# VectorE's order within a step of a tiled convolution: products first, projection copy last

## The diff under test

In VectorE's loop over the steps, the block that builds the diagonal matrices and copies the projection moves from before the Silu and norm products to after them. No instruction and no wait is added or dropped, and the other engines' programs are as they were. The copy of a k block that TensorE has turned (`kst`, L960) still comes first.

```diff
--- before.py
+++ after.py
@@ -966,16 +966,6 @@
                     for t in range(2):
                         dve.wait_ge(m_ss, 3 * t + 3)
                         dve.tensor_scalar(mb[t][:], mt[t][:], mss[:, t, 2:3], None, ALU.mult).then_inc(m_hb, 1)
-                if s < NBC:
-                    ct, tb = b_tile(s)
-                    p, o = ct % 2, tb * 512
-                    if tb == 0:
-                        if ct >= 2:
-                            dve.wait_ge(b_cv, (ct - 1) * NB)
-                        dve.tensor_tensor(dg[p][:], c.identb[:].unsqueeze(1).to_broadcast([128, 5, 128]),
-                                          cwt[:, ct, :].unsqueeze(2).to_broadcast([128, 5, 128]), ALU.mult).then_inc(b_dg, 1)
-                    dve.wait_ge(b_mm, s + 1)
-                    dve.tensor_copy(preb[p][:, 2 + o:2 + o + 512], ps[:, s % 2, :]).then_inc(b_pre, 1)
                 m, e = s - 6, s - 9
                 if 0 <= m < NQK and m % 2 == 0:
                     dve.wait_ge(b_sg, 3 * (m // 2) + 3)
@@ -990,6 +980,16 @@
                     dve.tensor_tensor(fst[f][:], sl[f][:], rsd[f][:], ALU.mult).then_inc(b_f, 1)
                 if 0 <= m < NQK and m % 2 == 0:
                     silu(m + 1)
+                if s < NBC:
+                    ct, tb = b_tile(s)
+                    p, o = ct % 2, tb * 512
+                    if tb == 0:
+                        if ct >= 2:
+                            dve.wait_ge(b_cv, (ct - 1) * NB)
+                        dve.tensor_tensor(dg[p][:], c.identb[:].unsqueeze(1).to_broadcast([128, 5, 128]),
+                                          cwt[:, ct, :].unsqueeze(2).to_broadcast([128, 5, 128]), ALU.mult).then_inc(b_dg, 1)
+                    dve.wait_ge(b_mm, s + 1)
+                    dve.tensor_copy(preb[p][:, 2 + o:2 + o + 512], ps[:, s % 2, :]).then_inc(b_pre, 1)
             for s in range(LZ):
                 if s == GM + 2:
                     gate_dve_tail()
```

## What the kernel has to compute

```python
h = rms_norm(x, norm_pre_w)
proj = h @ w_in                                  # 1024 -> 5648
aq, ak, av, bqkv, ba, bb, mq, z = split(proj)
y_a = axial_gqa_attention(aq, ak, av)
bqkv = silu(centred_short_conv(bqkv, conv_w))    # 5 taps, each channel alone, 1536 channels
bq, bk, bv = split(bqkv)                         # 4 heads of 128 each
# bq and bk: x * rsqrt(sum(x * x over the head) + eps)
y_b = rms_norm(bidir_gated_deltanet(bq, bk, bv, ...))
y_m = memory_cross_attention(mq, ...)
out = x + rms_norm(concat([y_a, y_b, y_m]) * silu(z) @ w_out)
```

## The kernel as it stood

| | before |
|---|---|
| time, median of 3 runs (lowest to highest) | 2604.7 us (2549.88 to 2775.33) |
| profiled execution | 2548.86 us, span of its slowest core 2547.3 us |
| busy share of the span | PE 94%, DVE 62%, ACT 67%, POOL 43% |
| stretch 300 to 340 us (q steps), busy of 40 us | PE 34.16, DVE 27.95, ACT 33.61, POOL 13.99; granted clock 1.00 |
| stretch 380 to 420 us (k steps), busy of 40 us | PE 34.22, DVE 31.39, ACT 31.51, POOL 20.03; granted clock 1.00 |
| first and last projection matmul of the 96 steps | 267.3 and 575.3 us |

### Its profile

The page is one execution under the profiler, slowest core; times in us unless marked ns, Lnnn a source line. Parts: engine busy times, 40 slices in busy tenths (PEclk is TensorE's granted clock), DMA queues, the critical chain, the costliest instruction groups (busy, mean ns, idle before and its releaser), DMA issues. The chain is left out here.

```text
span 2547.3 us, 88181 instructions; the slowest of 8 cores (2523.7 to 2547.3 us)
## 1 busy us (share of the span) xinstructions
PE 2395.7 (94%) x31454; PEld 1617.2 (63%) x31454; DVE 1591.1 (62%) x2579; ACT 1698.6 (67%) x3984; POOL 1100.2 (43%) x1110
## 2 busy tenths in 40 slices
PE   4899788899999979999999999999999999979998
PEld 2455233465444447887888887788888888764444
DVE  4788577723777725665666666666667666644544
ACT  4687588623444457888888888888888888861222
POOL 5788544305110024555555555555555555410000
PEclk9899899999999989999999999999999999989999
DMA  7754324536111533332333333222323232329873
GB/s 218 203 159 114 109 43 97 106 67 195 64 64 67 134 76 81 74 85 72 85 83 73 85 75 84 66 74 75 73 74 76 73 73 73 100 62 308 283 268 122
DMA packets 328324, 274.84 MB, mean 108 GB/s; under 512 B 171968, under 2 KB 291792, under 8 KB 327648
## 3 DMA queue, kind: packets, MB, share of 16 engines
q1 hardware_dynamic: 313712, 216.13, 33.0%
q0 software_dynamic: 14192, 53.07, 6.4%
HBM read 189.02 MB, written 80.08 MB: 106 GB/s over the span
## 5 line engine op out<-in xcount | busy, mean ns | idle before, releaser
L1666 ACT ACTIVATE sb_pT<-ps 128x384 bf16<-128x384 f32 (+1 forms) x2752 | 1086.7, 524 | 214.4 <-PE ps L1636 209.5
L1653 PE MATMUL ps<-sb_arena,sb_pT 128*128 128x129 bf16 x8192 | 914.5, 221 | 3.9 <-issue 3.0
L1636 PE MATMUL ps<-sb_qt,sb_arena 128*128 128x384 bf16 (+1 forms) x2752 | 899.2, 328 | 15.6 <-DMA sb_qt<-qT_s 7.7
L1653 PEld LDWEIGHTS ps<-sb_arena,sb_pT 128*128 128x128 bf16 x8192 | 693.2, 98 | 178.7 <-issue 6.6
L1636 PEld LDWEIGHTS ps<-sb_qt,sb_arena 128*128 128x128 bf16 x2752 | 269.4, 98 | 44.8 <-issue 20.2
L1337 DVE COPY sb_W<-ps 128x512 f32<-128x512 f32 x192 | 132.7, 691 | 232.3 <-PE ps L1196 232.0
L821 PE MATMUL ps<-sb_hT,sb_wbf 128*128 128x512 bf16 x1024 | 237.3, 379 | 1.4 <-DVE sb_fst L1001 1.4
L1196 PE MATMUL ps<-sb_W 64*64 64x128 f32 (+1 forms) x8192 | 215.0, 242 | 3.1 <-issue 2.2
L1196 PEld LDWEIGHTS ps<-sb_W 64*64 64x64 f32 x8192 | 186.0, 133 | 24.2 <-issue 4.0
L768 PE MATMUL ps<-sb_hT,sb_wbf 128*128 128x512 bf16 x768 | 186.3, 388 | 15.5 <-PEq L104 11.6
L924 ACT ACTIVATE sb_sl<-ps 128x512 f32<-128x512 f32 x128 | 76.3, 597 | 157.2 <-PE ps L821 155.2
(11 more groups left out here) (220 smaller groups left out, 3989.7 us busy)
## 6 DMA issues: line engine op xcount, KB each, us to landing
sb_xt<-x SPq DMA_DIRECT2D x64, 512.0 KB, 5.4
sb_arena<-w_in POOLq DMA_DIRECT2D x10, 2048.0 KB, 12.3
szT_s<-sb_fst SPq DMA_DIRECT2D x128, 128.0 KB, 1.9
sb_BQ<-qk_s SPq DMA_DIRECT2D x128, 128.0 KB, 2.1
sb_GR<-gr_s SPq DMA_DIRECT2D x128, 128.0 KB, 3.6
sb_KV<-kv_s SPq DMA_DIRECT2D x128, 128.0 KB, 2.9
sb_EG<-eg_s SPq DMA_DIRECT2D x128, 128.0 KB, 3.3
sb_sz<-szT_s SPq DMA_DIRECT2D x32, 512.0 KB, 8.6
```

The lines of the kernel that those rows point to most:

```text
L1636: pe.matmul(ps[:, hh % 4, 0:w * 128], kT[g][:, n * 128:(n + 1) * 128], qt[b % 2][:, 0:w * 128], start=True, stop=True).then_inc(a_s, 1)
L1653: i = pe.matmul(acc(a), pT[hh % NP][:, hs(a)], vp[g][:, kt, 0:129], start=(kt == 0 and a == 0), stop=(kt == NT - 1 and a == w - 1))
L1666: act.activation(out=pT[hh % NP][:, 0:w], in_=ps[:, hh % 4, 0:w], func=AF.Exp, scale=SCALE).then_inc(a_p, 1)
```

## Measured

The kernel now needs 1.2% less time.

| | before | after |
|---|---|---|
| time, median of 4 runs (lowest to highest) | 2582.42 us (2549.88 to 2775.33) | 2522.61 us (2517.73 to 2530.12) |
| ratio, 95% interval | | 0.9878 (0.9839 to 0.9918) |
| profiled execution, span of its slowest core | 2547.3 us | 2520.4 us |
| core 1: span | 2523.7 us | 2503.2 us |
| core 1: first to last convolution matmul of the 32 pairs (L733) | 196.3 us | 170.6 us |

In some runs the cores of one die had a lower clock than the others; the ratio leaves those runs out, the two medians don't, and so the ratio is the number to go by. It says that the kernel became 1.2% faster, 0.8% to 1.6%, which is 31 us of 2549.9 (21 to 41). On all eight cores the stretch of the pairs became shorter, from 196.3 to 200.8 us before to 170.5 to 172.1 us after. Core 1 is read from here on, in every kernel, since its granted clock in this stretch was 1.00 before and after.

A forecast was written before the change was run, and what follows sets the result against it. TensorE was taken to carry the period in the 64 q and k steps; its waits there, 28 us over some 30 pairs, taken at 85%, give 24 us off 2548.9 us: 2525 us, range 2508 to 2572.

The forecast's parts named there:

- The wait was named as the gain: Pairs of q and k steps: TensorE's wait for VectorE's second Silu product goes, 0.94 us each, some 30 pairs, 28 us.
- The term of 24 us: Tiled convolution's q and k steps: the gain expected, 85% of TensorE's 28 us of waits.
- The 15% kept back: Part of the 28 us not counted as gain, since ScalarE comes close to TensorE and first pairs fill the pipe.
- The whole was to end at 2525 us: Whole kernel: 2525 us from the profiled execution's 2548.9 us, a gain of 1%; chance 0.90 for within 2%.
- The products were to be made from about 407.5 us: VectorE, pair of k steps: the three products move into idle time before the projection lands, ending near 410 us.
- The copy, now last, was to be still in time: VectorE, pair of k steps: copy ends between 410.1 and 410.8 us, before TensorE's next projection is through at about 411.5.
- No new wait takes its place: TensorE, q and k steps: once the wait for the Silu product goes, no other wait replaces it.
- ScalarE was not to take over: Pair of q and k steps: ScalarE's own work is 5.3 us against TensorE's 5.7, so TensorE still sets the period.
- The named way to a slower end: Late root holds copy, convolution, then ScalarE's next Exp: about 1 us in each of 30 pairs, 2579 us; slower-by-over-2% chance 0.03.

## Afterwards

### Why the prediction was right

**The main cause.** In each pair of steps TensorE stood still ahead of the convolutions, until VectorE had made the second Silu product of an even step, which empties the PSUM bank that the pair writes. Its operands had long been ready: in the pair of k steps read before the change, ScalarE's part ended at 405.63 us and the product started at 411.42. It was late since VectorE, in its own program, first waited for the projection and copied it. With the products first that wait is gone: on one core TensorE's idle time there fell from 26.9 to 3.0 us, and the stretch of the 32 pairs from 196.3 to 170.6 us. With the even steps changed alone, the stretch took 170.9 us and the ratio was 0.9893 (0.9870 to 0.9916); with the odd steps alone, 196.5 us and 1.0003 (0.9977 to 1.0028). The gain is thus in the steps that have Silu products.

**Point by point.**

- *The wait was named as the gain, 0.94 us for each of some 30 pairs, 28 us in all, of which 85% was to come back.* There were 30 waits, but of 26.9 us: the two ahead of 300 us were 0.41 and 0.18 us, and not 0.94 each (core 6). The recorded wait fell by 23.9 us, which is 89%. The stretch became 25.7 us shorter: in q steps the period went from 6.26 to 5.22 us, by 1.04 us for a recorded wait of 0.97 us, since the recorded end of a matmul lies a little after the start that the next one can have: with no wait between them, the projection is recorded from 320.17 to 322.06 us and the convolution starts at 321.98. The term of 24 us was short by about 2 us. The 15% kept back for a ScalarE close to TensorE and for the first pairs was not lost to either: what stayed, 3.0 us, was 2.2 us behind norm products beside GpSimd's cast of weights and 0.8 us behind the gate's operations. That the 85% came out close is in part luck.
- *The whole was to end at 2525 us, 1% faster.* It ended at 2522.61 us, with a ratio of 0.9878 (0.9839 to 0.9918); 1% lies inside the interval. What the ratio shows above the 26 us of the stretch is within the spread between runs: on the core read above, the stretch began 2.6 us later than before, attention took 2.8 us more, and the whole span fell by 20.5 us.
- *The products were to be made from about 407.5 us, which is 1.7 us after the start of the pair of convolutions.* They started 2.33 us after it (406.62 - 404.29), since the copy of the turned k block comes first; that copy had been left out of this step.
- *The copy, now last, was to be still in time, ending by 410.8 us, 5.0 us after that start.* In a pair of k steps after the change it ended 5.0 us after it. It started 1.32 us ahead of the convolution that needs it. "No new wait takes its place" did not hold everywhere: TensorE waited for the copy twice in 32 pairs, 2.2 us.
- *ScalarE was not to take over, with 5.3 us of work in a pair against 5.7 of TensorE.* In k steps the period is TensorE's, 5.64 us. In q steps, which have no transposes, it is 5.22 us, and there ScalarE is busy for 57.69 of 58 us, and TensorE for all 58. ScalarE did not take over, but it has no margin left in the q steps. Since TensorE waits for nothing there, a further shortening of VectorE's part should bring nothing; no run tried it.
- *The named way to a slower end was a circle: a late root holds the copy, the copy the convolution, and that ScalarE.* VectorE did begin to wait for ScalarE's root, 6.2 us in 12 places, which it never did before. TensorE did not feel it: its two waits for the copy follow norm products slowed beside GpSimd, and its third follows the gate's operations. The circle did not come about.

**Two more runs set the mechanism in numbers.** A useless product put between the copy and the Silu products of the old order made TensorE's wait 19.2 us longer over 30 pairs, 0.64 us each, though VectorE had spent 39.1 us of that stretch of the old order waiting for projections. And with the second Silu product alone left behind the copy, the regular pairs had no wait at all, at the same 5.64 us, since one product of 0.6 us behind the copy still ends before TensorE's next projection does. Only in irregular steps did the wait return, 8.4 us in 6 places: 6.7 us in four where a new tile's diagonals stood ahead of the copy, one of them with a late store and one with the gate's operations, and 1.6 us in two behind norm products that GpSimd's cast of weights made longer. The stretch took 177.6 us; 171 to 174 had been expected, because these irregular steps had been left out of that sum.

The Trainium skill, "PSUM — Partial Sum Buffer", section "Engine vs sequencer instructions", says that the queues of ScalarE, VectorE and GpSimd are strict FIFO. The traces agree: of products whose operands were ready none started ahead of the copy that stood before them, which in a q pair of the old order was itself held for 1.78 us.

### What to carry to other kernels

In an engine's in-order loop, put work whose operands are ready ahead of a wait for work that is still being made, if anyone waits for it. To see whether this pays, take the last releaser ahead of the engine that sets the period, look up when that instruction's own operands were done, and count what stands between; the gain ends where that engine no longer waits, here after 1.04 us of a q pair, or where another engine is full. Sum the irregular steps by themselves (new tiles, parts of another stage slipped in, late stores): they use up slack that a regular step shows.

### What the runs showed of the hardware

VectorE's norm product, which reads two operands from SBUF, took 0.68 us by itself and up to 2.24 us beside GpSimd. After the change this is what stood behind one of TensorE's two waits for the copy (timeline, core 1; start us, length us; L538 is GpSimd's cast of weights, L980 the norm product, L945 the Silu product, L992 the copy, L733 the convolution):

```profile
360.49 1.88 POOL L538 TENSOR_TENSOR sb_wbf<-sb_arena,sb_npre 128x1024 bf16<-128x1024 f32 x1
360.75 2.18 DVE L980 TENSOR_TENSOR sb_fst<-sb_sl,sb_rsd 128x512 bf16<-128x512 f32 x1
```

```profile
363.03 0.69 DVE L945 TENSOR_TENSOR sb_sl<-ps,sb_sg 128x512 f32<-128x512 f32 x1
363.64 0.68 DVE L992 CAST sb_preb<-ps 128x512 bf16<-128x512 f32 x1
...
364.67 1.27 PE L733 MATMUL ps<-sb_preb,sb_dg 64*64 64x512 bf16 x20 [0.85 <-DVE sb_preb L992]
```

GpSimd's weight cast ran from 360.49 to 362.37 us. The product, started 0.26 us after it, ended at 362.93, 0.56 us after the cast's end, about as if it had begun only then: 1.5 us longer than the 0.68 us it takes alone. All that stood behind it came later, the copy among it, and TensorE waited for 0.85 us. The second wait, 1.31 us at 371.27, follows a norm product of 2.18 us beside the cast of 367.09 in the same way. The Silu product, with one operand in PSUM, took 673 to 693 ns in all 64 places, beside GpSimd too. By the Trainium skill, "SBUF — State Buffer", section "SBUF: two separate sides", VectorE with two SBUF inputs and a GpSimd operation that reads SBUF exclude each other for a whole instruction; these two agree with it. Over the 64 norm products the median fell from 946 ns before to 692 ns after. No run here takes that apart from the rest; it is not the cause of the gain, which is TensorE's wait for the Silu product, and that product kept its length.
